# Token-major mLSTM outputs, new edges of the first attention, a second ScalarE square and a folded third norm in a decoder step on eight cores

## Chip, cores and metric

The kernel runs as one program on all eight NeuronCores of one Trainium2 chip. Each core works on its own 128 of the 1024 prompt tokens and on one of the eight sample sequences; no core waits for another. The metric is the device time in microseconds (us) of the slowest core.

## The reference, cut to what matters

A decoder step of two layers. Layer 0 projects the tokens once and feeds two mixers: an mLSTM with a matrix state (four heads of 128) and a dilated attention with three rates (eight heads of 64), whose outputs are joined by one output projection. Layer 1 is a sliding-window attention. Each mixer and each squared-ReLU MLP is wrapped as a residual with a LayerNorm behind it.

```python
def layer_norm(x, g, b):
    mu = jnp.mean(xf, axis=-1, keepdims=True)
    var = jnp.mean(jnp.square(xf - mu), axis=-1, keepdims=True)
    y = (xf - mu) * lax.rsqrt(var + LN_EPS) * g + b
...
def sq_relu_mlp(x, w_up, w_down):
    return jnp.square(jax.nn.relu(x @ w_up)) @ w_down
...
def mlstm_chunk(carry, xs):
    b = jnp.cumsum(logf, axis=-1)
    a = b + m_prev[..., None]
    dmat = jnp.where(causal, b[..., :, None] - b[..., None, :] + logi[..., None, :], -jnp.inf)
    mt = jnp.maximum(a, jnp.max(dmat, axis=-1))
    wts = jnp.exp(dmat - mt[..., None])
    inter = jnp.exp(a - mt)
    sqk = jnp.einsum('bhtd,bhsd->bhts', q, k) * wts
    num = inter[..., None] * jnp.einsum('bhtd,bhde->bhte', q, c_prev) + jnp.einsum('bhts,bhse->bhte', sqk, v)
    nq = inter * jnp.einsum('bhtd,bhd->bht', q, n_prev) + jnp.sum(sqk, axis=-1)
    h = num / jnp.maximum(jnp.abs(nq), jnp.exp(-mt))[..., None]
...
        xp = layer_norm(ALPHA * xp + mix_p, ln1_g[layer], ln1_b[layer])
        xp = layer_norm(ALPHA * xp + sq_relu_mlp(xp, w_up[layer], w_down[layer]), ln2_g[layer], ln2_b[layer])
```

## The kernel before

**Units and steps.** All weights are cut into units of 128 x 1024 numbers (512 KB). `UNITS` lists them in the order in which they are used: the projections of layer 0 (mk, mv with mq between them, mo, then k2, k1, k0, then v2, v1, v0 with the queries q2, q1, q0 between them), `o` (output projection, 8 units), `up0` (32), `dn0` (8 blocks of 4 parts), then layer 1: ck, cv, cq, co, `up1` (32), `dn1` (8 of 4). `AFTER` hangs stages behind units (the mLSTM's `head` and `tail`, the attention, the norms), and `STEPS` is the resulting list. Every engine walks the same list in its own program, strictly in order, and meets the others through semaphores; so a stage on one engine is queued behind everything that stands earlier in the list on that engine. SyncE loads the weights in unit order into raw buffers, each load waiting for its buffer to come free.

**Layer 0 in split precision.** Up to the end of `dn0` each weight is split in two: ScalarE casts it to `w_hi` (L1274), VectorE subtracts to make `w_lo` (L1777), both in `convert`, and TensorE multiplies three times (`t_unit`: hi by hi, hi by lo, lo by hi, L844 to L846; `v_unit` is the same for values). There are two pairs of split buffers before the output projection and four behind it; a cast waits until the unit that used the buffer before is done. Layer 1 multiplies plain 32-bit numbers (`plain_unit`, L882); a 32-bit product is two matmul instructions in the trace. It has sixteen weight buffers.

**Tokens and banks.** A core's main columns are 264: a tile of 128 tokens, eight sample tokens, another tile of 128. `OW` = 136 of them are its own; layer 1's MLP works on these. PSUM has eight banks; the class `Psum` hands out who may fill a bank (`begin`) once its last reader has drained it.

**mLSTM.** Behind the last `mo` unit and behind each of the four `k2` units stands a head. `head(h)` on TensorE spreads two rows over all partitions (D from `m_u`, M from `m_m`, L988) and makes the scores S0 and S1 (L993, L995); ScalarE and VectorE make the weights `wt`, `wS` from them and scale the query `mqT`. `tail(h)` on TensorE makes the numerator feature-major in bank 7 (L1011 to L1014, 264 columns) and, with ones and a broadcast state `nbc` as the stationary operand, the normaliser in bank 3; ScalarE copies the normaliser out (`mT1`, L1422), and VectorE's tail (L1881 to L1886) takes the larger of its absolute value and `mEM`, the reciprocal of 264 columns, the gate `sigT` and the product into `mixA`. In head 0 VectorE also makes the reciprocal of all of `sigT` (L1875). The k2 units between are rotated: ScalarE copies out of PSUM (L1353), VectorE shuffles and multiplies (`swap`, L1911, L1913), GpSimd multiplies, VectorE adds (`join`, L1935). The order behind a k2 unit is tail(h), head(h+1), then the next unit.

**First attention.** Nine steps (four pairs of heads of tile 0, the sample, four pairs of tile 1). In step n VectorE normalises the rows of n, takes the masked maxima of n+1 (L1949) and copies a third of the transposed rows; ScalarE makes the exponentials of n+1 and copies the rest (L1439); TensorE turns the rows of n (L1090), makes the scores of n+2 and the values of n (L1120). Behind it `mixed` casts all eight parts of the joined output to `a_hi` (L1462) and subtracts `a_lo` (L1984) before the output projection.

**Norms.** Each block of a residual is shifted, squared and summed as it is made; `statistics` adds the rest with products by ones. Norms 0 and 1 aren't applied to the operand of the next projection: it multiplies the gain times the shifted block, two more columns carry the sums with the gain and the bias, and `correct` on VectorE puts mean and deviation in afterwards. Norms 2 and 3 are applied to the blocks themselves (`norm`, to `res`), and TensorE waits for `res` before `up1`. In `up0` ScalarE makes the relu and its square in `h_hi`, GpSimd squares again in full precision (L1619), and VectorE subtracts (`hidden_low`, L2007).

Of the kernel before, what the change touches and what calls it, by code (L numbers as in the profile page):

```python
# [7 lines left out]
F32 = mybir.dt.float32  # L8
# [203 lines left out]
def raw_slot(u):  # L212
    return slot(u, RAW0, RAW_EXT)
# [6 lines left out]
SHIFTED = ("up0", "ck", "cv")  # L220
# [12 lines left out]

RAW_BEFORE, PART_BEFORE = last_user(raw_slot), last_user(part_slot)


def chunks(kind):
# [24 lines left out]
    UNITS[U_OUT - 1]: ["attention", "mixed"],  # L262
# [61 lines left out]
def psum_uses():  # L324
    turn, late = 0, 0
    for what, s in STEPS:
        if what == "unit":
# [6 lines left out]
            elif not (kind.startswith("dn") and p):  # L334
                for c in range(len(chunks(kind))):
                    if s < U_OUT:
# [19 lines left out]
        elif s[0] == "head":  # L356
            for b, key in ((3, "D"), (4, "M"), (5, "S0"), (6, "S1")):
                yield (key, s[1]), f"B{b}", (b,)
        elif s[0] == "tail":
            yield ("num", s[1]), "B7", (7,)  # L360
            yield ("nq", s[1]), "B3", (3,)
# [109 lines left out]
def program(nc, a, o):  # L471
    with ExitStack() as ctx:
# [3 lines left out]
        def sb(nm, shape, dt=F32):  # L476
# [16 lines left out]
            in_turn(("sel", [HA, HA * P], F32), ("nbc", [P, 2, P], F32), ("ucol", [P, 52], F32), ("ew", [P, 36], F32),  # L493
# [7 lines left out]
                    ("res", [P, KT, MW], F32)),  # L501
            in_turn(("h", [P, 2, FF // P, MW], F32R)),
# [13 lines left out]
                    ("mE", [P, MW], F32), ("mEM", [P, MW], F32), ("mT1", [P, MW], F32), ("mfin", [HA, 2], F32),  # L516
# [18 lines left out]
        mixB, sel, nbc, ucol, ew, sc, m8, diag, wS = (T[n] for n in "mixB sel nbc ucol ew sc m8 diag wS".split())  # L535
# [4 lines left out]
        h_hi, h_lo, a_hi, a_lo = h_parts[:, 0], h_parts[:, 1], a_parts[:, 0], a_parts[:, 1]  # L540
        k_of = [T["k0"], T["k1"], T["k2"]]
# [5 lines left out]
        sigT, mkT, mmask, CH, C0, mE, mEM, mT1, kS, vS, wt, mk, mv, kST = (  # L547
            T[n] for n in "sigT mkT mmask CH C0 mE mEM mT1 kS vS wt mk mv kST".split())
# [23 lines left out]
        cols_ready, cols_sub, scaled, nbc_ready = (sem(n) for n in ("cols_ready", "cols_sub", "k_scaled", "nbc_ready"))  # L572
# [7 lines left out]
        res_odd = sem("res_odd")  # L580
        s_low_out, vn_in = sem("s_low_out"), sem("vn_in")
# [49 lines left out]
        def plain_moving(kind, k):  # L631

            if kind in ("ck", "cv"):
                return gd[:, k, :]
            if kind == "cq":
# [3 lines left out]
            return (c_mix if kind == "co" else res)[:, k, 0:OW]  # L639

        def res_ready(n, k):

            return (res_done, res_odd)[k % 2], KT // 2 * (n - 1) + k // 2 + 1

        def moving(kind):

            if kind == "dn0":
                return h_hi, h_lo
            if kind in SHIFTED:
                return g_hi, g_lo  # L650
            return (a_hi, a_lo) if AT[kind, 0, 0] >= U_OUT else (x_hi, x_lo)

# [76 lines left out]

        def norms_before(n):  # L730
# [16 lines left out]
        def shifted_index(u):  # L747

            kind, j, _ = UNITS[u]
            return j if kind == "up0" else FF // P + (kind == "cv")  # L750
# [11 lines left out]
        with nc.Block() as block:  # L762
# [52 lines left out]
            def _(pe):  # L815
# [4 lines left out]
                def t_unit(u):  # L820
# [5 lines left out]
                    for c, (b, e) in enumerate(chunks(kind)):  # L826
                        key = (kind, j, c)
                        if not down or p == 0:
# [5 lines left out]
                        for k in range(KT):  # L834
# [3 lines left out]
                            if kind in A_MADE and j == 0:  # L838
# [7 lines left out]
                            ins = pe.matmul(out, wl[:, ws], hi[:, kt, b:e], start=False, stop=last)  # L846
                        if down and p < 3:
# [4 lines left out]
                def operand_ready(kind, k):  # L852
# [3 lines left out]
                    elif kind in ("cq", "up1"):  # L856
                        pe.wait_ge(*res_ready(1 if kind == "cq" else 2, k))
# [6 lines left out]
                def plain_unit(u):  # L864
# [3 lines left out]
                    W = MW + 2 if kind in SHIFTED else OW  # L868
# [3 lines left out]
                    if kind in SHIFTED:  # L872
                        pe.wait_ge(vec_hi, 2)
                    for k in range(KT):
# [3 lines left out]
                        if kind == "ck" and k == KT - 1:  # L878
                            statistics(1)
# [65 lines left out]
                def cols():  # L945
# [6 lines left out]
                    pe.transpose(bank(7, 32, 36, slice(0, TD)), perm[:, S0:S0 + TD], ident[0:HA, 0:HA])  # L952
                    pe.matmul(bank(7, 36, 52), ones[0:HA, :], diag[:, :], start=True, stop=True).then_inc(*ps.filled("cols"))
# [44 lines left out]
                def tail(h):  # L998
# [3 lines left out]
                    pe.wait_ge(nbc_ready, h + 1)  # L1002
                    pe.wait_ge(*ps.free(("hist", 1)))
                    pe.wait_ge(*ps.free(("mv", "samples")))
                    before, sample, after = slice(0, P), slice(P, P + TD), slice(P + TD, MW)
                    for key, b, keyed, past, start_of, fresh in (
                            ("num", 7, [mv[:, i, h, 0:DA] for i in MAIN], CH[:, h, 0:DA], C0[:, h, 0:DA], vS[:, h, 0:DA]),
                            ("nq", 3, [ones[:, :]] * 2, nbc[:, 0, :], nbc[:, 1, :], ones[0:TD, :])):
                        begin((key, h))
# [1341 lines left out]
```

## Time and profile before

| | us |
|---|---|
| runs of the kernel before (three) | 931.02, 934.96, 939.82 |
| median | 934.96 |
| the profiled execution's own time | 940.45 |
| its span, slowest core (core 1) | 938.6 |
| spans of the eight cores | 924.0 to 938.6 |
| TensorE busy, core 1 | 883.7 |
| VectorE, ScalarE, GpSimd busy | 482.5, 349.2, 165.4 |

The span runs from the first to the last instruction of a core; the execution's own time is 1.85 us more. Times in the rows count from the span's start. Rows are of core 1 where no other core is named. A busy TensorE isn't TensorE at its peak: its clock can be granted in part, and the profile gives the granted clock of a stretch (1.00 is 2.4 GHz, 0.50 is 1.2 GHz).

### The profile page before, as it was taken

The page shows a single profiled execution, that of the slowest core. Times are in us where ns is not written, and L with a number is a line of the kernel's source. Part 1 is how long each engine was busy: PE and PEld are TensorE (multiplying, and loading weights), DVE is VectorE, ACT ScalarE, POOL GpSimd, SP SyncE. Part 2 cuts the span into 40 slices and gives each one's busy share as a digit, 9 for nine tenths or more (in the row PEclk, how much of TensorE's full clock was granted, in tenths as well). Part 3 has the DMA queues.
Part 4 walks back from the last instruction along what each step waited for, and adds up shares of the span by engine and source line. Part 5 has one row for each costly group of instructions (what it writes and reads, how often), then busy time and mean ns, then how long its engine had stood idle before and what let it go on. Part 6 is the DMA issues. An engine that isn't in the chain of part 4 may idle for free. (4 is left out here: it accounts for less than half of the span.)

```text
span 938.6 us, 17354 instructions; the slowest of 8 cores (924.0 to 938.6 us)
## 1 busy us (share of the span) xinstructions
PE 883.7 (94%) x7215; PEld 849.9 (91%) x7215; DVE 482.5 (51%) x890; ACT 349.2 (37%) x653; POOL 165.4 (18%) x201
## 2 busy tenths in 40 slices
PE   5999999999999899998898999999999989899995
PEld 5999999989999889988677999999999879799995
DVE  4264115776575542345775998886566464200002
ACT  4321233222336652223455566664343223333001
POOL 1100030312330010012400533330122321100011
PEclk9999999999999999999899888888999999999998
DMA  9364354010122212233905755556566953689830
GB/s 271 99 183 142 93 136 115 23 45 30 62 90 68 68 59 78 68 113 105 311 24 167 228 157 163 160 159 177 145 193 181 297 163 84 202 279 287 285 123 24
DMA packets 35069, 132.81 MB, mean 141 GB/s; under 512 B 4452, under 2 KB 5604, under 8 KB 34384
## 3 DMA queue, kind: packets, MB, share of 16 engines
q1 hardware_dynamic: 32528, 119.68, 42.3%
q0 software_dynamic: 2464, 12.04, 4.3%
q8 instruction: 57, 0.93, 0.4%
q14 instruction: 20, 0.16, 0.1%
HBM read 128.75 MB, written 9.77 MB: 148 GB/s over the span
## 5 line engine op out<-in xcount | busy, mean ns | idle before, releaser
L1777 DVE TENSOR_TENSOR w_lo<-w_raw,w_hi 128x1024 fp32r<-128x1024 f32 x123 | 168.9, 1378 | 164.8 <-ACT w_hi L1274 163.8
L1274 ACT CAST w_hi<-w_raw 128x1024 fp32r<-128x1024 f32 x123 | 128.6, 1047 | 227.6 <-PE ps L939 134.3
L927 PE MATMUL ps<-w_hi,x_hi 128*128 128x256 f32 (+1 forms) x416 | 118.7, 285 | 17.9 <-DVE x_lo L2166 10.0
L928 PE MATMUL ps<-w_lo,x_hi 128*128 128x256 f32 (+1 forms) x416 | 117.9, 283 | 0.0
L929 PE MATMUL ps<-w_hi,x_lo 128*128 128x256 f32 (+1 forms) x416 | 117.8, 283 | 0.0
L844 PE MATMUL ps<-x_hi,w_hi 128*128 128x264 f32 (+3 forms) x352 | 112.0, 318 | 0.7 <-DVE w_lo L1777 0.7
L845 PE MATMUL ps<-x_lo,w_hi 128*128 128x264 f32 (+3 forms) x352 | 110.6, 314 | 0.0
L846 PE MATMUL ps<-x_hi,w_lo 128*128 128x264 f32 (+3 forms) x352 | 110.4, 314 | 0.0
L927 PEld LDWEIGHTS ps<-w_hi,x_hi 128*128 128x128 f32 (+1 forms) x416 | 78.3, 188 | 19.3 <-issue 12.4
L2000 DVE SCALAR_TENSOR_TENSOR y<-res,ps 128x264 f32<-128x264 f32 (+1 forms) x32 | 11.5, 360 | 151.9 <-PE ps L882 127.3
L844 PE MATMUL ps<-g_hi,w_hi 128*128 128x266 f32 x256 | 79.0, 309 | 0.0
L845 PE MATMUL ps<-g_lo,w_hi 128*128 128x266 f32 x256 | 78.7, 307 | 0.0
L846 PE MATMUL ps<-g_hi,w_lo 128*128 128x266 f32 x256 | 78.6, 307 | 0.0
L928 PEld LDWEIGHTS ps<-w_lo,x_hi 128*128 128x128 f32 (+1 forms) x416 | 78.3, 188 | 0.0
L929 PEld LDWEIGHTS ps<-w_hi,x_lo 128*128 128x128 f32 (+1 forms) x416 | 78.3, 188 | 0.0
L844 PE MATMUL ps<-h,w_hi 128*128 128x264 f32 x256 | 74.6, 291 | 0.0
L846 PE MATMUL ps<-h,w_lo 128*128 128x264 f32 x256 | 74.3, 290 | 0.0
L845 PE MATMUL ps<-h,w_hi 128*128 128x264 f32 x256 | 74.2, 290 | 0.0
L844 PEld LDWEIGHTS ps<-x_hi,w_hi 128*128 128x128 f32 x352 | 68.1, 193 | 2.7 <-DVE w_lo L1777 1.7
L845 PEld LDWEIGHTS ps<-x_lo,w_hi 128*128 128x128 f32 x352 | 68.2, 194 | 0.0
L846 PEld LDWEIGHTS ps<-x_hi,w_lo 128*128 128x128 f32 x352 | 68.0, 193 | 0.0
L844 PEld LDWEIGHTS ps<-g_hi,w_hi 128*128 128x128 f32 x256 | 55.9, 218 | 0.3 <-DVE g_lo L2031 0.2
(388 smaller groups left out, 1901.7 us busy)
## 6 DMA issues: line engine op xcount, KB each, us to landing
w_raw<-in_w SPq DMA_DIRECT2D x165, 512.0 KB, 4.6
w_hi_plain<-in_w SPq DMA_DIRECT2D x20, 512.0 KB, 5.6
w_lo_plain<-in_w SPq DMA_DIRECT2D x20, 512.0 KB, 5.7
x_raw<-in_x SPq DMA_DIRECT2D x8, 516.0 KB, 13.3
out_cache<-in_cache SPq DMA_DIRECT2D x8, 512.0 KB, 6.9
kc<-in_kc POOLq DMA_DIRECT2D x1, 2304.0 KB, 11.2
vc<-in_vc POOLq DMA_DIRECT2D x1, 2304.0 KB, 19.5
out_cache<-in_cache SPq DMA_DIRECT2D x3, 672.0 KB, 6.3
```

The lines of the kernel that those rows point to most:

```text
L844: pe.matmul(out, wh[:, ws], hi[:, kt, b:e], start=first, stop=False)
L845: pe.matmul(out, wh[:, ws], lo[:, kt, b:e], start=False, stop=False)
L846: ins = pe.matmul(out, wl[:, ws], hi[:, kt, b:e], start=False, stop=last)
L927: pe.matmul(out, xh, wh[:, k, :], start=kt == 0 and (i == 1 if tiles[0] == "near0" and i < 2 else i % 2 == 0), stop=False, skip_group_chec ...
L928: pe.matmul(out, xh, wl[:, k, :], start=False, stop=False, skip_group_check=True)
L929: ins = pe.matmul(out, xl, wh[:, k, :], start=False, stop=kt == KT - 1, skip_group_check=True)
L1274: act.copy(w_hi[part_slot(v)][:, :], raw[raw_slot(v)][:, :]).then_inc(whi, 1)
L1777: dve.tensor_tensor(w_lo[s][:, :], raw[raw_slot(v)][:, :], w_hi[s][:, :].bitcast(F32), ALU.subtract).then_inc(wlo, 1)
L2000: dve.scalar_tensor_tensor(out=y[:, j, 0:W], in0=res[:, j, at:at + W], scalar=ALPHA, in1=bank(BANK[key], 0, W), op0=ALU.mult, op1=ALU.add) ...
```

## The change

- **mLSTM.** The M product, `nbc` and the normaliser's products go. `tail(h)` on TensorE makes one result `tok` in bank 7 with tokens on the partitions: for each of the two tiles, weights by values and query by state, over 129 columns, of which the last is the normaliser; and the same for the eight sample tokens. VectorE's tail takes the normaliser from that column, floors it with a column `em` (made in `cols`, with three more transposes and two more exponentials there), and multiplies into `mtok`. A new stage `back(h)` turns `mtok` with three transposes into bank 7, and VectorE multiplies by `sigT` into `mixA`. The order is tail(h), head(h+1), back(h); behind the last k2 unit tail, state, back.
- **First attention.** The last query unit uses bank 5, `maxima_of(0)` stands ahead of its join, and the wait for v0 stands behind the first scores. The first two output weights are converted inside the attention (VectorE in steps 2 and 3) and no longer ahead of it; the raw buffers are numbered so that two more weights can be loaded during the attention. The joined output gets a place `om` of its own; its parts are cast and subtracted during the attention, the last four from PSUM directly. TensorE makes the first four of eight parts of output units 0 and 1 around the last step.
- **up0.** ScalarE makes the second square; GpSimd makes none.
- **Third norm.** `up1` is a shifted unit now, as `up0`, `ck` and `cv`: 138 columns, `statistics(2)` ahead of its last part, `sums_copy` and `correct`; the residual of `dn1` is restored by three VectorE operations a block.

```diff
-SHIFTED = ("up0", "ck", "cv")
+SHIFTED = ("up0", "ck", "cv", "up1")
...
+OUT_WEIGHTS = {2: U_OUT - 2, 3: U_OUT - 1}
+MIX_AT = {4: (0, 1), 5: (2, 3)}
...
-    ("k2", 0, 0): [("tail", 0), ("head", 1)], ("k2", 1, 0): [("tail", 1), ("head", 2)],
-    ("k2", 2, 0): [("tail", 2), ("head", 3)], ("k2", 3, 0): [("tail", 3), "state"],
+    ("k2", 0, 0): [("tail", 0), ("head", 1), ("back", 0)], ("k2", 1, 0): [("tail", 1), ("head", 2), ("back", 1)],
+    ("k2", 2, 0): [("tail", 2), ("head", 3), ("back", 2)], ("k2", 3, 0): [("tail", 3), "state", ("back", 3)],
...
@ TensorE
-                    for key, src in (("D", m_u), ("M", m_m)):
-                        begin((key, h))
-                        pe.matmul(bank(BANK[key, h], 0, MW), sel[:, h * P:(h + 1) * P], src[:, :], start=True, stop=True).then_inc(*ps.filled((key, h)))
+                    begin(("D", h))
+                    pe.matmul(bank(3, 0, MW), sel[:, h * P:(h + 1) * P], m_u[:, :], start=True, stop=True).then_inc(*ps.filled(("D", h)))
...
+                    begin(("tok", h))
+                    for at, cols_ in ((0, slice(0, P)), (DA + 1, slice(P + TD, MW))):
+                        out = bank(7, at, at + DA + 1)
                         for i in range(2):
-                            pe.matmul(bank(b, 0, MW), keyed[i], wt[:, h, i, :], start=i == 0, stop=False)
+                            pe.matmul(out, wt[:, h, i, cols_], mv[:, MAIN[i], h, :], start=i == 0, stop=False)
+                        pe.matmul(out, mqT[:, h, cols_], CH[:, h, :], start=False, stop=True)
+                    out = bank(7, S_TOK, S_TOK + DA + 1, slice(0, TD))
+                    pe.matmul(out, mqT[:, h, P:P + TD], C0[:, h, :], start=True, stop=False)
+                    pe.matmul(out, wS[:, h, :], vS[:, h, :], start=False, stop=True).then_inc(*ps.filled(("tok", h)))
+
+                def back(h):
+                    begin(("num", h))
+                    pe.transpose(bank(7, 0, P), mtok[:, 0, :], ident[:, :])
+                    pe.transpose(bank(7, P, P + TD), mtok[0:TD, 2, :], ident[0:TD, 0:TD])
+                    pe.transpose(bank(7, P + TD, MW), mtok[:, 1, :], ident[:, :]).then_inc(*ps.filled(("num", h)))
...
                     for n, (t, u) in enumerate(ATT):
+                        if n == NA - 1:
+                            t_unit(U_OUT, range(0, 4))
                         turn_probabilities(n)
+                        if n == NA - 1:
+                            t_unit(U_OUT + 1, range(0, 2))
...
                         values(n)
+                    t_unit(U_OUT + 1, range(2, 4))
...
@ ScalarE
+                        act.wait_ge(corrected, i + 1)
+                        act.activation(to, to, ACT.Relu, bias=sums[:, i % 8, 1:2]).then_inc(relu0_done, 1)
+                        act.wait_ge(relu0_done, n + 1)
+                        act.activation((h_hi if kind == "up0" else h1)[:, j, :], to, ACT.Square).then_inc(h_hi_done, 1)
                         if kind == "up0":
+                            if j >= 2:
+                                act.wait_ge(h_lo_done, j - 1)
+                            act.activation(relu2[:, j % 2, :], to, ACT.Square).then_inc(squared, 1)
...
+                        if n + 1 in OUT_WEIGHTS:
+                            convert(OUT_WEIGHTS[n + 1])
+                        if n in MIX_AT:
+                            act.wait_ge(*ps.free(("num", HA - 1)))
+                            for k in MIX_AT[n]:
+                                act.copy(om_hi[:, k, :], mixA[:, k, :]).then_inc(a_hi_done, 1)
...
+                    act.wait_ge(*ps.full(("out", 1)))
+                    for i in range(4):
+                        act.copy(by_residue(om_hi[:, 4 + i, P + TD:]), turned_back(i)).then_inc(a_hi_done, 1)
...
@ VectorE
                 def tail(h):
...
+                    dve.wait_ge(*ps.full(("tok", h)))
+                    dve.scalar_tensor_tensor(out=scale, in0=by_group(7, DA, DA + 1), scalar=-1.0, in1=floor, op0=ALU.mult, op1=ALU.max)
+                    link(dve.scalar_tensor_tensor(out=low, in0=sample[:, DA:DA + 1], scalar=-1.0, in1=em[0:TD, 8 + h:9 + h], op0=ALU.mult, op1=ALU.max))
+                    dve.tensor_tensor(scale, by_group(7, DA, DA + 1), scale, ALU.max)
+                    link(dve.tensor_tensor(low, sample[:, DA:DA + 1], low, ALU.max))
+                    dve.reciprocal(mden[:, 4:6], mden[:, 0:2])
+                    link(dve.reciprocal(mden[0:TD, 6:7], low))
+                    dve.tensor_tensor(mtok[:, 0:2, :], by_group(7, 0, DA), mden[:, 4:6].rearrange("p (t o) -> p t o", o=1).broadcast_to([P, 2, DA]), ALU.mult)
+                    dve.tensor_scalar(mtok[0:TD, 2, :], sample[:, 0:DA], mden[0:TD, 6:7], None, ALU.mult).then_inc(*ps.drained(("tok", h)))
+
+                def back(h):
                     dve.wait_ge(*ps.full(("num", h)))
-                    dve.tensor_tensor(mixA[:, h, :], bank(7, 0, MW), mT1[:, :], ALU.mult).then_inc(*ps.drained(("num", h)))
+                    dve.tensor_tensor(mixA[:, h, :], bank(7, 0, MW), sigT[:, h, :], ALU.mult).then_inc(*ps.drained(("num", h)))
...
                         normalise(n)
+                        if n in OUT_WEIGHTS:
+                            convert(OUT_WEIGHTS[n])
+                        for k in MIX_AT.get(n - 1, ()):
+                            dve.wait_ge(a_hi_done, k + 1)
+                            dve.tensor_tensor(om_lo[:, k, :], mixA[:, k, :], om_hi[:, k, :].bitcast(F32), ALU.subtract).then_inc(a_lo_done, 1)
...
+                    dve.wait_ge(a_hi_done, KT)
+                    for i in range(4):
+                        hi = by_residue(om_hi[:, 4 + i, P + TD:])
+                        ins = dve.tensor_tensor(by_residue(om_lo[:, 4 + i, P + TD:]), turned_back(i), hi.bitcast(F32), ALU.subtract)
...
@ GpSimd
-                def square(u):
-                    f = UNITS[u][1]
-                    pool.wait_ge(relu0_done, f + 1)
-                    if f >= 2:
-                        pool.wait_ge(h_lo_done, f - 1)
-                    pool.tensor_tensor(relu2[:, f % 2, :], relu[:, f % 2, :], relu[:, f % 2, :], ALU.mult).then_inc(squared, 1)
```

## Rows read from the trace of the kernel before

**Rows 1.** The view by core: span, mean granted clock.
```profile
core 1: 938.6 us, clock 0.951
...
core 4: 933.1 us, clock 0.969
```
**Rows 2.** The page's busy times: us, share of the span, instructions.
```profile
PE 883.7 (94%) x7215; PEld 849.9 (91%) x7215; DVE 482.5 (51%) x890; ACT 349.2 (37%) x653; POOL 165.4 (18%) x201
```
**Rows 3.** TensorE's waits by releaser: us in total, times, longest.
```profile
PE ps L882 <- ACT res L1503: 3.8, 2, 3.5
...
PE ps L1061 <- DVE q L1933: 2.2, 1, 2.2
PE ps L844 <- DVE a L1984: 2.2, 1, 2.2
...
PE ps L1163 <- DVE y L2038: 1.1, 2, 0.6
PE ps L1120 <- DVE pT L1975: 0.9, 1, 0.9
```
**Rows 4.** TensorE's timeline from head 0's tail: start, duration, instruction, [idle before].
```profile
164.91 1.05 PE L1011 MATMUL ps<-wt,mv 128*128 128x264 f32 x4
...
166.78 1.16 PE L1011 MATMUL ps<-wt,ones 128*128 128x264 f32 x4
...
169.28 0.71 PE L988 MATMUL ps<-m_u,sel 4*128 4x264 f32 x2 [0.47 <-ACT mT L1422]
...
171.58 0.42 PE L844 MATMUL ps<-x_hi,w_hi 128*128 128x320 f32 x1
```
**Rows 5.** TensorE's groups by shape, 150 to 230 us: count, busy, mean ns.
```profile
L973 PE MATMUL ps<-mv,mk 128*128 128x129 f32 x16 | 2.1, 281 | 0.0
```
**Rows 6.** VectorE's timeline behind head 0.
```profile
157.67 6.75 DVE L1875 RECIPROCAL sigT<-sigT 128x1056 f32<-128x1056 f32 x1
...
172.16 0.48 DVE L1935 TENSOR_TENSOR k<-k,sw 128x320 f32<-128x320 f32 x1
```
**Rows 7.** Timeline of all engines behind the k2 unit of head 1.
```profile
184.54 0.63 PEld L1011 LDWEIGHTS ps<-wt,mv 128*128 128x128 f32 x3
...
187.26 1.77 DVE L1777 TENSOR_TENSOR w_lo<-w_raw,w_hi 128x1024 fp32r<-128x1024 f32 x1
...
188.96 0.48 DVE L1935 TENSOR_TENSOR k<-k,sw 128x320 f32<-128x320 f32 x1
```
**Rows 8.** VectorE's groups in the attention: a one-column operation.
```profile
L1953 DVE TENSOR_SCALAR stat<-stat 128x1 f32<-128x1 f32 x7 | 1.1, 154 | 0.2
```
**Rows 9.** Windows of core 1: busy us by engine, granted clock, DMA share, GB/s.
```profile
171.92:175.33 3.41, 3.41 (x15) 3.41 (x14) 3.31 (x6) 0.00 (x0) 0.00 (x0) 0.50 0.47 145
...
442.17:455.22 13.05, 8.51 (x81) 5.73 (x82) 10.70 (x25) 4.03 (x7) 9.57 (x20) 0.61 0.80 241
455.22:501.20 45.98, 42.98 (x764) 33.70 (x762) 31.45 (x82) 25.03 (x55) 2.76 (x4) 1.00 0.34 110
...
806.80:810.21 3.41, 3.32 (x15) 3.00 (x15) 1.47 (x6) 0.98 (x3) 2.02 (x4) 0.50 0.00 0
```
**Rows 10.** ScalarE's timeline at the attention's end.
```profile
501.24 1.06 ACT L1453 COPY mixB<-ps 128x128 f32<-128x128 f32 x4 [2.44 <-PE ps L1120]
```
**Rows 11.** A window of core 7 in up0, columns as in rows 9.
```profile
580.00:610.00 30.00, 30.00 (x244) 30.00 (x243) 29.42 (x42) 20.68 (x41) 11.01 (x11) 1.00 0.61 179
```
**Rows 12.** VectorE's groups by shape in that window.
```profile
L2007 DVE TENSOR_TENSOR h<-relu,h 128x264 fp32r<-128x264 f32 x11 | 9.4, 858 | 0.0
...
L2056 DVE TENSOR_TENSOR relu<-relu,lnr 128x264 f32<-128x264 f32 x10 | 4.3, 433 | 0.3
```
**Rows 13.** TensorE's timeline at the end of layer 1's output projection.
```profile
799.83 1.55 PE L882 MATMUL ps<-c_mix,w_raw 128*128 128x136 f32 x12
```
**Rows 14.** A window of core 4 at the start of up1, columns as in rows 9.
```profile
799.30:806.10 6.80, 6.41 (x27) 6.22 (x28) 2.08 (x7) 2.20 (x6) 2.60 (x4) 0.50 0.15 43
```

More of the change, by code:

```diff
@@ L546, in program @@
         r_l, r_f = r_l[0:HA, :], r_f[0:HA, :]
[L547 to L548 removed]
+        sigT, mkT, mmask, CH, C0, mE, mtok, kS, vS, wt, mk, mv, kST = (
+            T[n] for n in "sigT mkT mmask CH C0 mE mtok kS vS wt mk mv kST".split())
         mqT = mixA
@@ L1245, in _ @@
                     if what == "unit":
-                        (v_unit if UNITS[s][0] in V_KINDS else plain_unit if s >= U_F else t_unit)(s)
+                        if s in (U_OUT, U_OUT + 1):
+                            t_unit(s, range(4, KT))
+                        else:
+                            (v_unit if UNITS[s][0] in V_KINDS else plain_unit if s >= U_F else t_unit)(s)
                     elif isinstance(s, tuple):
-                        {"head": head, "tail": tail, "shift": shift, "norm": norm, "heads": heads}[s[0]](s[1])
+                        {"head": head, "tail": tail, "back": back, "shift": shift, "norm": norm, "heads": heads}[s[0]](s[1])
                     elif s in stages:
@@ L1418, in head @@
                     act.activation(wS[:, h, :], wS[:, h, :], ACT.Exp, bias=ucol[0:TD, 32 + h:33 + h]).then_inc(w_ready, 1)
-                def tail(h):
-                    act.wait_ge(*ps.full(("nq", h)))
-                    act.copy(mT1[:, :], bank(3, 0, MW)).then_inc(*ps.drained(("nq", h)))
                 def exponentials(n):
@@ L1571, in _ @@
                 act.wait_ge(consts_in, 16 * 2)
-                stages = dict(gate=gate, rows1=gate_logs, cols=cols, kt=kt, hist=hist, head=head, tail=tail, attention=attention,
-                              mixed=mixed, shift=shift, norm=norm, heads=heads, first_turns=first_turns, window=window)
+                stages = dict(gate=gate, rows1=gate_logs, cols=cols, kt=kt, hist=hist, head=head, attention=attention,
+                              shift=shift, norm=norm, heads=heads, first_turns=first_turns, window=window)
                 for what, s in STEPS:
@@ L1595, in _ @@
                     elif isinstance(s, tuple):
-                        stages[s[0]](s[1])
+                        if s[0] not in ("tail", "back"):
+                            stages[s[0]](s[1])
                     elif s.startswith("s_") and s[2:] in V_KINDS:
@@ L2175, in _ @@
                 dve.wait_ge(consts_in, 16 * 2)
-                stages = dict(rows1=rows1, rows2=rows2, rows3=rows3, cols=cols, head=head, tail=tail, state=state, attention=attention,
-                              mixed=mixed, norm=norm, heads=heads, s_scores=s_scores, first_turns=first_turns, window=window)
+                stages = dict(rows1=rows1, rows2=rows2, rows3=rows3, cols=cols, head=head, tail=tail, back=back, state=state, attention=attention,
+                              norm=norm, heads=heads, s_scores=s_scores, first_turns=first_turns, window=window)
                 for what, s in STEPS:
@@ L2199, in _ @@
                             blocks(s)
-                        convert(s)
+                        if s not in OUT_WEIGHTS.values():
+                            convert(s)
+                        if s == U_OUT - 1:
+                            maxima_of(0)
                         if todo and kind != "ck":
```

216 lines of the change are left out of this document (111 added, 105 removed).

## The prediction

> **What bounds the kernel now.** I read the spans by core first: the slowest core of the profiled run is core 1, and the cores with more half clock or less clock are the longer ones [rows 1]. The page's busy times come next: TensorE is busy 94% of the span [rows 2], so the reader should look for its idle time and its clock, and for whatever shortens its own instruction stream; an engine that is merely busy elsewhere costs nothing. The waits of TensorE by releaser then show where idle time is bunched [rows 3]: the third norm, the start of the first attention, its end. Four places of this list are what the change edits; the others (the first 10 us, the far gather, the window attention) it leaves alone. Last I read each place as a timeline, because a wait that is removed is worth only what the next-latest event leaves.
>
> **Part 1, mLSTM outputs token-major.** Now, from the start of a head's tail products to the next k2 unit, 6.67 us pass (164.91 to 171.58): numerator 1.87, normaliser the same again from 166.78, a wait of 0.47, two broadcast products (D and M, about 0.55 each) and the scores [rows 4]. The change removes the normaliser, M (0.55) and the wait, and replaces the numerator by eight products of 129 columns; one such instruction takes 2.1/16 = 0.13, two make a product, so 8 x 0.26 = 2.1. Three transposes of the same width come back later, 3 x 0.13 = 0.4 [rows 5]. The instruction stream alone is then 2.1 + 1.9 (D and scores) + 0.4 = 4.4 instead of 6.67: a gain of 2.3 per head, some 9 in all.
>
> But `back(h)` is queued on TensorE ahead of the next k2 unit, it waits for the VectorE tail (bank 7 drained, `mtok` written), and VectorE reaches that tail only after it has finished rotating the k2 unit before. In head 0 VectorE is held for 6.75 by the reciprocal of `sigT`, which stays, and the last `join` of k2(0) ends at 172.64 [rows 6]. In head 1 the unit is done by 184.54, where the tail's first operand is loaded; the cast of the next weight, the ScalarE copy, shuffle, split (1.77) and join follow in series to 189.44 [rows 7], and nothing of that series is edited. The old tail came after it as well, but there nobody but the next head's tail waited for it. The new tail is eight small operations in four linked pairs; a 128x1 operation takes 0.15 [rows 8] and a link costs a few hundredths more, the wide multiply is at most the 0.48 of the join in [rows 6]: 1.3 in all (bounds 1.0 and 2.2). With 0.1 to the wait and 0.4 of transposes, the next unit starts 1.8 after the join.
> - Head 0: 172.64 - 0.27 (the two `nbc` copies fall away) + 1.8 = 174.2 against 171.58: 2.6 later, less 0.6 for the M product of head 0 itself: +2.0. TensorE idles 4.9 there.
> - Heads 1 and 2: 189.44 + 1.8 = 191.2. The same point of head 1 before, its tail start 184.54 [rows 7] plus 6.67, is 191.2: nothing won. Idle 2.3 each.
> - Head 3: the state products (sixteen instructions of [rows 5], 2.1, and eight small ones, about 1) stand in place of the next head's scores; the transposes still come last: -0.2.
>
> Three transposes more in `cols`, and two exponentials ahead of the drain that the key scaling waits for: +0.4 (0 to 0.8). Sum without clock: +2.2, so the whole 9 is handed over to waits; if VectorE's tail were done in time it would be -9.
>
> Clock: behind head 0's wait of 0.47 the granted clock is 0.50, that is 1.2 GHz, for 3.41 us (one more such stretch follows head 2), and over the 13 us behind the last query unit, where the first attention starts with two waits, its mean is 0.61 [rows 9]. A stretch of 3.41 costs at most 1.7. Four longer waits instead of three short ones: I take one and a half stretches more, +2.5 (0 to +6). The Trainium skill (TensorE: Matmul & The Clock Gate, Part 1: The HAM clock gate) says that the half clock is the resting state and that an idle TensorE falls back into it; the trace agrees in the first, second and last stretch of [rows 9]. By it every one of the four waits would end in a half-clock stretch, and this term would be +3.4. Part 1: **+4.7**.
>
> **Part 2, edges of the first attention.** Start: the ScalarE copy that frees the bank for the first scores stands behind the cast of the second output weight, which waits for that weight's DMA. Both casts and splits move into the attention, the last query unit gets a bank of its own, and `maxima_of(0)` is moved ahead of the last join: the first scores can start when the unit ends, 2.2 earlier [rows 3]. The second wait (row maxima, then scores) stays. At least 2.2 is won; if the clock stayed at 2.4 GHz the 8.5 of work in these 13 us would shrink by about 3, and then the exponential, not TensorE, is late. I take -3.5 (-2.2 to -5).
>
> Inside: two casts (1.04) and two splits (up to 1.77 [rows 7]) now lie among nine steps of about 5 us, in which VectorE is busy 31.5 of 46 us and TensorE has 3.0 idle [rows 9]. VectorE has 1.6 of slack in a mean step, so a split can make it late once; the two row buffers hide most: +0.5 (0 to 2). Queued behind each split are the maxima of the next step, for which the scores after next wait. The two weight loads moved to the early slots stand at the head of SP's queue, with nothing behind them that is needed before the attention ends.
>
> End: TensorE waits 0.9 ahead of the last values and 2.2 behind them [rows 3]. The first half of two output units needs only head parts made earlier. Six products of it (0.74) go between the last transposes and values, six behind the values; twelve more go ahead of the last transposes, where TensorE does not wait, and only change places. Behind the last values stand four ScalarE copies (1.06 [rows 10]; all four, since VectorE waits for the fourth), one VectorE subtraction (0.3) and the hops (0.2): 1.6 less 0.74 leaves 0.85 of idle time in place of 2.2. Won: 0.74 + 1.34 = **-2.1** (-1 to -3). Next late is the split of the third output weight, 0.3 at most.
>
> **Part 3, ScalarE squares twice.** In up0, on a core at full clock, VectorE is busy 29.4 of 30 us [rows 11], with `hidden_low` at 0.86 while GpSimd squares; the two-input multiply of the same shape, with GpSimd idle, takes 0.43 [rows 12]. Without the GpSimd square VectorE has 0.4 of slack in each unit of 2.97 and TensorE alone sets the pace. ScalarE gets 0.43 more, 2.6 of 2.97; the chain cast, relu, square, square still ends before the next sums. I take -1.1 on full-clock cores (0 to -2), from a unit at 2.97 against TensorE's own 2.94; nothing on core 1, whose clock is 0.81 in this stage and whose TensorE is slower than VectorE.
>
> **Part 4, third norm folded.** Now TensorE waits 0.6 for the last block and 3.5 for the normalised rows, and starts up1 at half clock [rows 3, 9]. After: seven eighths of the first up1 unit (1.7) run under the last block's shift and square, and six banks (11 us) let TensorE run on while VectorE ends the norm. Removed: 4.0, and the half clock behind it: 1.7 on core 1, 3.4 on core 4, where it lasts 6.8 [rows 14]. Added: two columns on 136 in 512 products of 1.55/12 = 0.129 [rows 13], 0.97. VectorE's two corrections and ScalarE's sums, relu and square (0.3 each at this width) fit in a unit of 1.9; the three restoring operations run before the dn1 block they serve. Part 4: **-4.8** on core 1, **-6.5** on core 4.
>
> **The sum.** The profiled execution took 940.45, 1.85 more than its span of 938.6, and is the slow end of the three runs; their median of 934.96 is what core 4 would set (933.1 + 1.85). Core 1: +4.7 - 3.5 + 0.5 - 2.1 - 4.8 = -5.2, to 935.2 on the profile's own scale. Core 4: +4.7 - 3.5 + 0.5 - 2.1 - 1.1 - 6.5 = -8.0, to 927.0. From the median, the mean of both, -6.6: **928.5**.
>
> **Rivals.**
> 1. No wait at `back`: VectorE's tail is done when the next head's scores end. Then part 1 gives -9 + 0.4 and the two half-clock stretches (-3.4), and the time is about 912. For it speaks that VectorE sheds a reciprocal and four more passes over 264 columns per head; against it that it is late by work ahead of the tail, not by the tail. Chance 0.10.
> 2. The gains of parts 2 and 4 are given back: the splits inside the attention push the maxima (up to 2 in several steps), and up1 waits for corrections. Price 5 to 6, time 934. Against it: the slacks named above. Chance 0.20.
> 3. Half clock through the mLSTM heads, the slower side. A k2 unit with its rotation fills the time between heads (171.58 to 184.54, 11.3 at full clock). If the idle 2.3 to 4.9 ahead of each keeps the clock at 1.2 GHz for a whole unit, a unit costs 11.3 more; two units beyond the forecast give 951, and from 1.4 units on the kernel is over 1% slower. For it: 0.50 already follows waits of 0.47. Against: the rows show 3.41 at a time and then 1.00 again. The Trainium skill (the same page, HAM oscillation) has a kernel that starts cold in each iteration behind a wait; that is this rival. Chance 0.06.
>
> **How the numbers follow.** The forecast keeps 0.64, between 923 and 934 by its bounds. 1% of the median is 9.3, about what a measurement of this kernel tells from no change: faster means under 925.6, slower over 944.3. Faster: rival 1 and a quarter of the forecast, 0.26. Slower: most of rival 3, 0.05. The rest, 0.69, is within 1%. The range runs from 918, short of rival 1, to 937, past rival 2.
>
> **What would show it.** A wait of TensorE for `mtok` at the first transpose of `back`, near 5 for head 0 and 2 to 2.5 for heads 1 and 2, on the line of `back`; head to k2 unit still 6.6; scores at the end of the last query unit without a wait; one wait under 1 before the output projection; no wait at up1; `hidden_low` at 0.43 to 0.5. The prediction is wrong if the waits at `back` are missing, if they are doubled by the clock, or if TensorE waits inside up1.

## Result and the profile after

The changed kernel takes 928.11 us (median of 13 runs, 925.38 to 930.2); the kernel before took 934.64 in the same series. The ratio is 0.9932, 95% interval [0.9907, 0.9956]: a gain of 0.4 to 0.9%, inside the 1% that the prediction called no change. All ratios here leave out executions in which a die ran slow at a lower clock, so they can differ a little from the quotient of the two medians. The profiled execution took 930.2, with core 1 the longest again:

```profile
core 1: 928.4 us, clock 0.970
...
core 4: 924.4 us, clock 0.974
```

Against [rows 1] core 1 is 10.2 us shorter, but more than that is not the change's. Cores 0 and 1 of the earlier execution ran for 159 us (508 to 667 on core 1) at a granted clock of 0.81, which no core does now; this stretch holds the whole of up0, which took 8.9 longer there, and the first part of dn0, which took 3.2 longer. So I compare stages, each by its median over the eight cores, from the start of one stage's first TensorE instruction to that of the next; the last row begins at the end of layer 1's output projection. The last two columns are experiments, told below.

| stage of TensorE, us | before | after | forecast of the change | part 1 undone | `back` later |
|---|---|---|---|---|---|
| start to the first head | 150.6 | 151.4 | +0.4 | 151.4 | 151.7 |
| mLSTM heads, to the first k1 unit | 78.0 | 84.0 | +4.3 | 78.0 | 67.5 |
| k1 to the end of the last query unit | 213.0 | 214.3 | 0 | 215.9 | 217.5 |
| to the first transposes of the attention | 10.9 | 7.0 | -3.5 | 7.0 | 7.6 |
| attention with two output units | 57.1 | 56.0 | -1.6 | 56.1 | 55.7 |
| six output units, two up0 units | 29.5 | 27.9 | 0 | 28.0 | 29.5 |
| rest of up0 | 89.3 | 89.3 | -1.1 | 89.3 | 89.3 |
| third norm and up1 | 67.1 | 60.9 | -5.7 | 60.9 | 60.9 |

The remaining stages are within 0.1 of each other, apart from dn0 on cores 0 and 1 before and from the window attention, which takes 38.8 to 42.4 us over the cores before and 38.7 to 44.9 after.

TensorE's waits on core 1 (releaser, total, times, longest), to be read beside [rows 3]:

```profile
PE ps L1052 <- DVE mtok L1932: 11.0, 4, 5.3
...
PE ps L1101 <- DVE stat L2000: 2.4, 1, 2.4
...
PE ps L874 <- DVE g_lo L2087: 1.8, 1, 1.8
...
PE ps L1079 <- DMA smask<-in_c_smask: 1.2, 1, 1.2
PE ps L874 <- DVE om L2037: 0.8, 1, 0.8
...
PE ps L1160 <- ACT mixB L1495: 0.4, 1, 0.4
```

Gone are 3.5 of the 3.8 for the normalised rows and the 2.2 in front of the first scores; 2.2 ahead of the output projection became 0.8. New are 11.0 us in four waits on `back`'s first transpose, one for the sample mask and one for `mixB`.

The 1.8 for `g_lo`, ahead of up0, isn't new: cores 2 to 7 had it before, and only cores 0 and 1, at their lower clock, had not. The largest wait on `mtok` is head 0's, on TensorE's timeline (start, duration, instruction, [idle before]), which answers to [rows 4]:

```profile
164.94 0.61 PE L1043 MATMUL ps<-mv,wt 128*128 128x129 f32 x4
...
167.00 0.71 PE L1023 MATMUL ps<-m_u,sel 4*128 4x264 f32 x2
...
168.73 0.20 PE L1030 MATMUL ps<-mixA,kST 128*8 128x8 f32 x2
174.22 0.47 PE L1052 MATMUL ps<-ident,mtok 128*128 128x128 f32 x1 [5.29 <-DVE mtok L1932]
...
174.95 0.61 PE L874 MATMUL ps<-x_hi,w_hi 128*128 128x320 f32 x1
```

The token-major products and the next head's take 4.0 us (164.94 to 168.93), and then TensorE stands still. VectorE's timeline of the same stretch, beside [rows 6]:

```profile
157.88 6.75 DVE L1917 RECIPROCAL sigT<-sigT 128x1056 f32<-128x1056 f32 x1
...
170.68 1.76 DVE L1825 TENSOR_TENSOR w_lo<-w_raw,w_hi 128x1024 fp32r<-128x1024 f32 x1
172.36 0.48 DVE L1986 TENSOR_TENSOR k<-k,sw 128x320 f32<-128x320 f32 x1
172.76 0.15 DVE L1925 SCALAR_TENSOR_TENSOR mden<-ps,em 128x2 f32<-128x2 f32 x1
...
173.83 0.33 DVE L1932 TENSOR_SCALAR mtok<-ps,mden 8x128 f32<-8x128 f32 x1
```

The eight operations of the new tail take 1.33 (172.76 to 174.09). They are late because the k2 unit's last join ends only at 172.76, and that is late because of the reciprocal. What follows such a wait is in the windows of core 1 (busy us by engine, the granted clock, then DMA), which begin and end where the granted clock changes:

```profile
170.40:180.60 10.20, 6.38 (x24) 6.14 (x25) 5.89 (x19) 1.11 (x3) 0.95 (x1) 0.50 0.19 51
180.60:194.30 13.70, 12.31 (x77) 10.89 (x75) 6.80 (x18) 3.03 (x6) 3.75 (x3) 1.00 0.00 0
194.30:201.10 6.80, 5.89 (x22) 5.64 (x23) 3.08 (x12) 1.11 (x3) 0.00 (x0) 0.50 0.26 80
201.10:214.70 13.60, 12.57 (x78) 11.14 (x77) 6.52 (x15) 3.03 (x6) 3.76 (x3) 1.00 0.00 0
214.70:221.50 6.80, 5.54 (x21) 5.29 (x22) 3.37 (x15) 1.11 (x3) 0.00 (x0) 0.50 0.24 81
```

TensorE works 6.38 + 5.89 + 5.54 = 17.8 us at 1.2 GHz here. At 2.4 GHz this would have taken at least half, so at most 8.9 are lost; the first experiment puts the loss at 7.6. Before there were two stretches of 3.4 in the same stage of this core (the first of them is in [rows 9]). A k2 unit with one of them takes 12.96, one without takes 11.43, so the two cost 3.1. The half clock thus costs about 4.5 more on core 1.

The fold of the third norm did what it was to do: behind the output projection that [rows 13] ends, the timeline has the statistics' eight products inside the first up1 unit and no wait, where TensorE waited 0.6 for the last block and 3.5 for rows of the norm before [rows 3].

```profile
796.81 1.57 PE L916 MATMUL ps<-gd,w_raw 128*128 128x138 f32 x12
798.22 0.40 PE L1206 MATMUL ps<-st,ones 128*128 128x136 f32 x2
798.46 0.39 PE L1208 MATMUL ps<-y,ones 128*128 128x136 f32 x2
798.69 0.40 PE L1211 MATMUL ps<-st,ones 128*128 128x136 f32 x2
798.92 0.40 PE L1213 MATMUL ps<-st,ones 128*128 128x136 f32 x2
799.15 2.04 PE L916 MATMUL ps<-gd,w_raw 128*128 128x138 f32 x16
```

### The profile page after: what moved, and what is told of

Read it like the earlier page. It is cut to its first block and busy times, and to the rows that moved or that the text cites. A ratio compares the mean times of both kernels' runs of the same rounds, so it can differ in the third digit from the quotient of the medians.

```text
span 928.4 us, 17395 instructions; the slowest of 8 cores (919.1 to 928.4 us)
## 1 busy us (share of the span) xinstructions
PE 869.9 (94%) x7190; PEld 834.5 (90%) x7190; DVE 485.2 (52%) x977; ACT 362.3 (39%) x713; POOL 128.6 (14%) x165
## 5 line engine op out<-in xcount | busy, mean ns | idle before, releaser
L874 PE MATMUL ps<-x_hi,w_hi 128*128 128x264 f32 (+3 forms) x352 | 114.2, 325 | 0.7 <-DVE w_lo L1825 0.7
L875 PE MATMUL ps<-x_lo,w_hi 128*128 128x264 f32 (+3 forms) x352 | 112.7, 320 | 0.0
L876 PE MATMUL ps<-x_hi,w_lo 128*128 128x264 f32 (+3 forms) x352 | 112.5, 320 | 0.0
L874 PE MATMUL ps<-g_hi,w_hi 128*128 128x266 f32 x256 | 73.8, 288 | 1.8 <-DVE g_lo L2087 1.8
L876 PE MATMUL ps<-g_hi,w_lo 128*128 128x266 f32 x256 | 73.2, 286 | 0.0
L875 PE MATMUL ps<-g_lo,w_hi 128*128 128x266 f32 x256 | 73.1, 286 | 0.0
L874 PE MATMUL ps<-h,w_hi 128*128 128x264 f32 x256 | 72.9, 285 | 0.0
L874 PEld LDWEIGHTS ps<-x_hi,w_hi 128*128 128x128 f32 x352 | 70.5, 200 | 2.5 <-DVE w_lo L1825 1.7
L875 PE MATMUL ps<-h,w_hi 128*128 128x264 f32 x256 | 72.6, 284 | 0.0
L876 PEld LDWEIGHTS ps<-x_hi,w_lo 128*128 128x128 f32 x352 | 69.9, 199 | 0.0
L2112 DVE SCALAR_TENSOR_TENSOR relu<-lnr,sums,ps 128x264 f32<-128x264 f32 (+1 forms) x64 | 27.0, 422 | 48.3 <-ACT sums L1517 48.2
```

Source lines behind the costliest of these rows:

```text
L874: pe.matmul(out, wh[:, ws], hi[:, kt, b:e], start=first, stop=False)
L875: pe.matmul(out, wh[:, ws], lo[:, kt, b:e], start=False, stop=False)
L2112: dve.scalar_tensor_tensor(out=dst, in0=lnr[:, 1, 0:W], scalar=sums[:, i % 8, 0:1], in1=bank(BANK[key], 0, W), op0=ALU.mult, op1=ALU.subtr ...
```

## Experiments

Seven kernels, each the changed kernel with one edit (the last with two). The times of before beside them are 933.42 for the first four and 933.4 for the other three.

**`back` behind the next k2 unit.** The transposes go to bank 4, free since the broadcast product M left it, and wait for `mtok` one unit later; head 3 stays as it was.

```
-    ("k2", 0, 0): [("tail", 0), ("head", 1), ("back", 0)], ("k2", 1, 0): [("tail", 1), ("head", 2), ("back", 1)],
...
+    ("k2", 0, 0): [("tail", 0), ("head", 1)], ("k2", 1, 0): [("back", 0), ("tail", 1), ("head", 2)],
...
-    yield ("num", s[1]), "B7", (7,)
+    b = 7 if s[1] == HA - 1 else 4
+    yield ("num", s[1]), f"B{b}", (b,)
...
+    pe.wait_ge(*ps.free(("tok", h)))
```

> The transposes of `back` for heads 0 to 2 move behind the next k2 unit, into bank 4. Theory A (the waits at `back` and the half clock behind them are what token-major costs): the three waits of 5.29, 2.29 and 2.30 us on core 1 go, and with them most of the half-clock stretches of 10.2, 6.8 and 6.8 us that begin there (up to 11.9 us lost in them). From the first head's scores to the first k1 unit the median over cores falls from 84.0 us to between 62 (all of both) and 74 (the waits alone); I expect 67. Time 911 (906 to 918). Theory B (the token-major products and the transposes cost the time themselves, whatever stands between): the waits go but the stage stays above 80, time 925 to 929.

Measured: 912.51 us, ratio to before 0.9749 [0.9702, 0.9797]. The stage takes 67.5 on every core. Of the waits on `mtok` one is left, head 3's, and the transposes of the others stand between unit and tail without a wait:

```profile
PE ps L1055 <- DVE mtok L1935: 0.7, 1, 0.7
...
180.24 0.31 PE L877 MATMUL ps<-x_hi,w_lo 128*128 128x320 f32 x1
180.39 0.27 PE L1055 MATMUL ps<-ident,mtok 128*128 128x128 f32 x1
...
180.91 0.61 PE L1044 MATMUL ps<-mv,wt 128*128 128x129 f32 x4
```

The whole stage in one window, of this kernel:

```profile
151.80:219.30 67.50, 66.77 (x421) 60.08 (x421) 47.89 (x121) 17.45 (x38) 15.01 (x12) 1.00 0.14 46
```

and of the changed kernel:

```profile
151.70:237.10 85.40, 74.43 (x422) 67.62 (x421) 48.21 (x121) 17.80 (x38) 15.01 (x12) 0.86 0.12 33
```

TensorE does the same instructions in both, VectorE and ScalarE the same work; 17.9 us are gone on this core. The waits fall from 11.0 to 0.7, by 10.3, of which 5.29 + 2.29 + 2.30 = 9.9 are the three of heads 0 to 2. The other 7.6 are what the half clock cost. Theory B falls. This version beats both kernels. Some of its gain comes back: 3.1 in the key and query units, behind which stands the clock, below.

**One reciprocal per head.**

```
-                        link(dve.reciprocal(sigT[:, :, :], sigT[:, :, :]))
...
                 def back(h):

+                    link(dve.reciprocal(sigT[:, h, :], sigT[:, h, :]))
                     dve.wait_ge(*ps.full(("num", h)))
```

> The reciprocal of the output gates, 6.75 us for all four heads inside head 0, becomes one reciprocal per head (about 1.7 us) on VectorE behind each head's tail, while TensorE does the transposes. If the reciprocal is what makes head 0's wait longer than the others, it falls from 5.29 us to 2.3 to 2.9 and those of heads 1 and 2 stay at 2.3 to 2.9; the stage falls from 84.0 to 80 to 82, time 924 to 926. If head 0 waits for ScalarE's exponentials or the k2 unit's rotation instead, its wait stays at 5 and the time at 928.

Measured: 925.45 us, 0.9886 [0.9832, 0.9939]; the stage takes 81.8. Its waits on core 1:

```profile
PE ps L1052 <- DVE mtok L1931: 8.0, 4, 2.3
```

The longest is 2.3 instead of 5.3, the total 3.0 less. So head 0's extra wait is the reciprocal. What is common to all heads is VectorE's rotation of the k2 unit ahead of the tail; in head 1 of the changed kernel split, join and tail stand without a gap up to the 195.2 at which TensorE goes on:

```profile
191.66 1.76 DVE L1825 TENSOR_TENSOR w_lo<-w_raw,w_hi 128x1024 fp32r<-128x1024 f32 x1
193.35 0.48 DVE L1986 TENSOR_TENSOR k<-k,sw 128x320 f32<-128x320 f32 x1
193.75 0.15 DVE L1925 SCALAR_TENSOR_TENSOR mden<-ps,em 128x2 f32<-128x2 f32 x1
```

The stage wins 2.2 of the 3.0, as half clock still follows waits of 2.3: 20.5 us of it on five cores and 17.1 on three, where the changed kernel has 17.1 on five and 23.9 on three.

**The second square back on GpSimd** (part 3 undone).

```
-    act.activation(relu2[:, j % 2, :], to, ACT.Square).then_inc(squared, 1)
...
+    pool.tensor_tensor(relu2[:, f % 2, :], relu[:, f % 2, :], relu[:, f % 2, :], ALU.mult).then_inc(squared, 1)
```

> Part 3 undone alone: GpSimd squares again. The prediction's term: VectorE's subtraction goes back from about 0.4 to 0.86 us, and the stage from the third up0 unit to the first dn0 unit grows from 89.3 us by 1.1 (to 90.4), time 929. Rival: TensorE alone sets the pace of that stage, VectorE's busy share was no bound; the subtraction grows but the stage stays at 89.3 within 0.1, time 928.

Measured: 928.39 us, 0.9925 [0.9889, 0.9961], and 89.30 us for the stage, as with the square on ScalarE and as before. VectorE's groups of core 4 from 560 to 620 us (busy, mean ns | idle), with the square on GpSimd:

```profile
L2066 DVE TENSOR_TENSOR h<-relu,h 128x264 fp32r<-128x264 f32 x20 | 17.2, 858 | 0.0
L2117 DVE SCALAR_TENSOR_TENSOR relu<-lnr,sums,ps 128x264 f32<-128x264 f32 x20 | 9.7, 487 | 0.4
```

and in the changed kernel:

```profile
L2112 DVE SCALAR_TENSOR_TENSOR relu<-lnr,sums,ps 128x264 f32<-128x264 f32 x21 | 10.3, 489 | 9.6 <-ACT sums L1517 9.6
...
L2061 DVE TENSOR_TENSOR h<-relu,h 128x264 fp32r<-128x264 f32 x20 | 8.5, 426 | 0.0
```

The subtraction halves, as the prediction had it from [rows 12], and the 9 us become idle time of VectorE ahead of its next correction. The windows say why TensorE has nothing of it: it is busy 60.0 of the 60 us in both, with 486 products in both. The Trainium skill (SBUF — State Buffer, Who interferes with whom) says that a VectorE instruction with two inputs in SBUF contends with a GpSimd instruction that reads SBUF; the trace agrees, with 858 ns beside GpSimd's squares and 426 without.

**Part 1 undone.** Numerator, normaliser and the broadcast products D and M are as before; parts 2 to 4 are as in the changed kernel. The edit is long and not printed.

> Part 1 undone alone: the old numerator, normaliser and broadcast products, parts 2 to 4 as in the changed kernel. If token-major alone makes the mLSTM stage longer, that stage returns from 84.0 to 78.0 us, and if the half clock it leaves behind also makes the key and query units 1.3 us longer, that stage returns from 214.3 to 213.0; time 921 (919 to 923). If the loss belongs to something else of the change (weights loaded in other slots, the longer queue of casts), the mLSTM stage stays near 84 and the time at 927 to 929.

Measured: 920.39 us, 0.9834 [0.9781, 0.9888]. The stage returns to 78.0, so part 1 alone makes it 6.0 longer. Token-major outputs with `back` later (912.51) are 7.9 faster than this kernel. The k1 and query units don't return to 213.0: they take 215.9, so their 1.3 is no half clock left behind by the heads. That half of the expectation falls. The start stays at 151.4 without the added transposes of `cols`, which so cost nothing that shows.

**Row maxima behind the last join.**

```
+                        if todo and kind != "ck":
+                            join(s, todo[-1])
                         if s == U_OUT - 1:
                             maxima_of(0)
-                        if todo and kind != "ck":
-                            join(s, todo[-1])
```

> The row maxima of the first attention step stand behind the last join of the query units again, everything else of part 2 stays. Theory: moving them ahead of that join won less than it seems, since the join is what the loads of the sample mask wait for; with the join first, TensorE's wait for `smask` (1.16 us on core 1) goes, and the first transposes come later by the join, 0.5 to 1.5 us. From the end of the query units to the first transposes 7.5 to 8.5 instead of 7.0 us, from there to the output projection 44 to 45 instead of 45.6; time 928 (927 to 929). Rival: the order ahead of the join is worth the whole start of part 2; the first stage goes back to 9 or more and the time to 930.

Measured: 931.66 us, 0.9976 [0.9957, 0.9995]. The first transposes come 8.4 us after the query units, 1.4 later than in the changed kernel (7.0) and 2.5 earlier than before (10.9). The wait for `smask` is gone, but the stage behind it shrinks by 0.4 only (55.7 with the output units), not by 0.6 to 1.6. So the order wins about a third of the start, and other work is late right behind the mask. The time is 3.5 above the changed kernel's, where 927 to 929 was expected; these two stages explain 1.0 of it, and the rest stays open.

**Output units whole behind the attention.**

```
-                        if n == NA - 1:
-                            t_unit(U_OUT, range(0, 4))
                         turn_probabilities(n)
-                        if n == NA - 1:
-                            t_unit(U_OUT + 1, range(0, 2))
...
-                    t_unit(U_OUT + 1, range(2, 4))
```

> TensorE computes the first two output units whole behind the attention; the operands stay as in the changed kernel. The prediction's reckoning of the end: 0.74 us of products lie under the wait behind the last values, and 0.74 under the one ahead of them. Then the wait behind the last values grows from 0.79 to about 1.55, a wait of 0.5 to 0.9 appears ahead of them, and the attention with its two output units takes 57.3 to 57.6 instead of 56.0 us; time 929.5. Rival: the products only change places, 56.0 to 56.3 and time 928.

Measured: 929.24 us, 0.9956 [0.9938, 0.9973], and 56.2 us for the attention with its output units: the rival. TensorE's timeline on core 1:

```profile
503.38 1.76 PE L1160 MATMUL ps<-pT,v 128*64 128x128 f32 x40 [0.88 <-DVE pT L2022]
505.07 0.39 PE L874 MATMUL ps<-om,w_hi 128*128 128x264 f32 x1
...
506.52 0.28 PE L876 MATMUL ps<-om,w_lo 128*128 128x264 f32 x1
506.78 0.39 PE L874 MATMUL ps<-om,w_hi 128*128 128x264 f32 x1
```

The wait ahead of the last values is back, 0.88, as the expectation had it; behind them there is none at all, where it had 1.55. The first twelve products of the first unit need only head parts and cover the 1.6 by themselves. Cut into pieces, those products are used up ahead of the values, and 0.79 of waiting appears behind.

**`back` later, and the sample mask between the two cache loads.** The mask goes where the low parts of x lay, and `pT1` takes its old place.

```
     pool.dma_start(kc[:, :, :], a["kc"]).then_inc(att_in, 16)
+    pool.dma_start(smask[:, :], a["c_smask"]).then_inc(att_in, 16)
     pool.dma_start(vc[:, :, :], a["vc"]).then_inc(vc_in, 16)
```

> The transposes of `back` for heads 0 to 2 behind the next k2 unit, as before, and the sample mask loaded between the two cache loads, into space that is free when the last query unit ends. If the wait for `smask` (1.0 us on the slowest core of the kernel with `back` later) was TensorE's latest event there, the stage from the first transposes to the output projection falls from 45.3 to 44.3 us and the time to 911.5; if the exponentials or maxima of the step are right behind it, the wait changes its name and the time stays at 912.5.

Measured: 914.24 us, 0.9792 [0.9772, 0.9812], no better than `back` later alone and above both times expected. There is no wait for `smask`, and the time from the first transposes to the output projection is 45.4 (45.3 with the wait). The attention's third and fourth step take 5.85 and 5.79 us on core 1, start of turn to start of turn, where before the change they took 5.40 and 5.21: these are the two steps that got a cast and a split of an output weight. So they are 1.0 us longer, and with the late mask of the changed kernel 1.4 (6.69 and 5.31). That the 1.0 is the splits follows from their place alone: no run takes them out.

## Why the prediction was right, and where it was not

The total was right: 928.5 forecast, 928.11 measured. Its terms were not all so, and that it came so near is partly luck: the medians of the table add up to -4.7, not to the -6.6 forecast. The time goes by the slowest core, and why that one gained more isn't worked out.

- **Part 1, the waits: right in place and size.** About 4.9, 2.3 and 2.3 were forecast at the first transpose of `back`; on core 1 they are 5.29, 2.29 and 2.30. Head 3 waits 1.1, for which no line was put down. The tail was put at 1.3 and took 1.33. The reciprocal's share is shown by giving each head its own. Rival 1 put the time without these waits at 912; with them taken away by another order it is 912.5, though its sum has 12.4 for the heads, which gained 10.4.
- **Part 1, the sum without clock: mis-sized**, +2.9 for +1.8 in the heads. With `back` later the stage takes 67.5, at full clock throughout and with 0.7 of waiting; with the changed kernel's 11.0 of waiting that makes 77.8. Before, less 3.1 for its two half-clock stretches, it is 74.9. Most of the miss is head 0: counted from the head's first product, the next unit starts at 23.29 instead of 20.39, 2.9 later for +2.0 (0.2 of it is half clock in the transposes). The 0.6 put down for the M product did not come, as VectorE's reciprocal starts only 0.26 earlier behind that first product (6.22 instead of 6.48), about the 0.27 of the `nbc` copies.
- **Part 1, the clock: a little low**, +3.1 on the median core for +2.5 (84.0 - 77.8, less 3.1 before), and +4.5 on core 1 (85.4 - 77.8, less 3.1), both inside its 0 to +6. Five cores have 17.1 us of half clock in the stage; core 1 is one of three with 23.9. The estimate beside the sentence on the Trainium skill (TensorE: Matmul & The Clock Gate, Part 1: The HAM clock gate), +3.4, lies between the two. Together the heads took +6.0 for +4.3. Rival 3, a whole unit at half clock behind each wait, did not come: the stretches on core 1 end after 6.8 to 10.2, before the next wait.
- **Part 2, start: right**, -3.9 for -3.5. The order of maxima and join is 1.4 of it; the free bank and the moved cast share the rest, which no run divides.
- **Part 2, inside: mis-sized**, at the top of its bounds. From the first transposes to the end of the last values but one, 453.28 to 497.10 before and 458.38 to 504.11 after on core 1, it is +1.9 for +0.5. Of this 1.0 lies in the two steps with the splits. Another 0.4 was not forecast, the wait for the mask on top of them: its load is issued by GpSimd behind the last join, 5.6 us after the end of the query units before and 5.4 after (issued 447.75, landed 463.9 before; 456.72 and 472.5 after), while the transposes now come 4 us earlier. With the join ahead of the maxima it is issued at 3.4 and the wait is gone. A further 0.5 is the step in which TensorE waits 0.45 for `mixB`.
- **Part 2, end: size right, mechanism wrong.** From there to the end of two output units, 12.3 on the same core became 10.3, -2.0 for -2.1. But the products "under the wait" win nothing that shows: with whole output units the attention takes 56.2 instead of 56.0, and this stretch 10.2. What won is among what that kernel keeps: head parts that are ready early, casts straight from PSUM, weights converted inside the attention; no run divides these.
- **Part 3: wrong.** -1.1 was forecast and 0.0 came. VectorE's relief was as forecast; the step that failed is "from a unit at 2.97 against TensorE's own 2.94". 89.3 us on every core at full clock, before, after and with the square put back, shows TensorE at its own pace already, 2.98 a unit over 30 units, beside a VectorE that is 98% busy [rows 11].
- **Part 4: right, somewhat more than forecast**, -5.6 on core 1 for -4.8 and -6.9 on core 4 for -6.5. No run undoes it alone; the account is read from the traces. The waits went as described, and the two columns cost less than the 0.97 put down: one product takes 117.5 ns instead of 115.8, start to start, 0.85 us over 512.
- **Not forecast at all**: +1.3 in the key and query units and -1.6 in the first up0 units. Both are half clock behind waits that the change doesn't touch; in up0 five cores had 3.4 us of it behind the wait for `g_lo` before, and none has now. In the far gather TensorE waits 3.00 us in either kernel. Core 2 before:

```profile
310.90:339.00 28.10, 25.11 (x210) 24.89 (x211) 14.76 (x20) 17.23 (x11) 1.09 (x2) 1.00 0.19 57
```

and core 4 after, the same wait and the same unit:

```profile
320.90:351.80 30.90, 27.89 (x211) 27.63 (x211) 14.87 (x20) 17.24 (x11) 1.14 (x2) 0.89 0.17 52
```

Before, six cores of eight have no half clock in these units; after, each has one stretch of 3.4 or stretches of 6.8 and 3.4; with part 1 undone, two cores have none. That the clock is the difference is in these rows; what decides whether the same wait is followed by half clock stays open. The prediction counted such stretches only at places that the change edits.

## What to carry to other kernels

A product that feeds a second, dependent instruction on the same engine should have a whole unit of other work between the two: here the shorter instruction stream lost 6.0 us with the dependent transposes right behind, and won 10.4 (78.0 to 67.5) with one unit between, for a bank that had just come free. Price such a wait at its length plus the half clock behind it, which here cost three quarters as much again on core 1 (10.3 and 7.6). An engine at 98% beside a TensorE without a gap is no bound: look for TensorE's idle time ahead of it before giving its relief a price.

## What the hardware showed that was not expected

- The same 3.00 us wait of TensorE was followed by a granted clock of 1.00 on one core and by 6.8 us of 0.50 on another. The rule of the Trainium skill that an idle TensorE falls back to the half clock (TensorE: Matmul & The Clock Gate, Part 1: The HAM clock gate) holds for the three waits of 2.3 to 5.3 in the mLSTM heads, on all eight cores, and does not for this one. Before, seven cores had 3.4 us of 0.50 behind two of their three waits of 0.47.
- Half clock costs less than a factor of two: products of 320 columns start 0.267 us apart at 0.50 and 0.147 at 1.00 (changed kernel, core 1).
- Cores 0 and 1 showed a granted clock of 0.81 for 159 us, from the output projection through up0 into dn0, in the execution before, while cores 2 and 3 of the same die showed none of it; in the profiled execution after, no core did.
